# Two-layer block on one core: the context's additions, squares, scalings and turns among the first pieces of the odd layer's projection

## The edit

It moves work of the context stream, and it splits one wait in two. No instruction of arithmetic is added or taken away.

- VectorE's additions for the context, `comb` 4 to 7 of the last group, leave the place between the latent tiles' scalings and stand behind the splits of pieces (1,2) (4 and 5) and (1,3) (6 and 7).
- ScalarE's squares of tiles 2 and 3 stand behind the copies of (1,4) and (1,5); VectorE's scalings of them behind the splits of (1,5) and (1,6).
- TensorE's turns of the context stand behind piece (2,0); the two halves of its `stream_split` behind the splits of (2,3) and (2,6).
- In layer 0, `gated_out` copies all of the latent stream first, then the context's, with a signal `gated_x` behind the first; `combine` waits for `gated_x` before its first product, and for the rest before product 4.
- At the end of the experts VectorE waits for its own additions of the latent tiles only.

```diff
-CTX_TURNS = (1, 3)
+CTX_TURNS = (2, 0)
+CTX_ADDS, CTX_SQUARES, CTX_SCALES, CTX_SPLITS = {2: (4, 5), 3: (6, 7)}, {4: 2, 5: 3}, {5: 2, 6: 3}, {3: 0, 6: 1}
...
                 def combine(g):
 
                     b.drained(moe, (g, "gate"))
-                    b.drained(moe, (g, PER_GROUP - 1, "y"))
                     for n in range(2 * tiles):
                         t, c = n // 2, n % 2
+                        if n == 0 and streams == 2:
+                            pe.wait_ge(sem("gated_x"), (g + 1) * PER_GROUP)
+                        elif n == (2 * TT if streams == 2 else 0):
+                            b.drained(moe, (g, PER_GROUP - 1, "y"))
                         b.vacant("comb" + L, (g, n))
...
-            def stream_split(name, s, tok):
+            def stream_split(name, s, tok, halves=range(2)):
...
-                for half in range(2):
+                for half in halves:
...
-            square_sums(X, od_xn, 4, lambda t: x_done(act, 0, t), range(TT, 4))
             for what, c, t in odz_schedule():
                 if what == "w":
                     if not early_split("odz", c, t):
                         z_split("odz", c, t)
-                    if (c, t) == (CTX_TURNS[0], CTX_TURNS[1] + 2):
-                        stream_split("n1c", 1, 16)
+                    if c == 1 and t in CTX_SQUARES:
+                        square_sums(X, od_xn, 4, lambda t: x_done(act, 0, t), [CTX_SQUARES[t]])
+                    if c == 2 and t in CTX_SPLITS:
+                        stream_split("n1c", 1, 16, [CTX_SPLITS[t]])
...
+            def combine_add(layer, g, n):
+                name, t, c = f"comb{layer}", n // 2, n % 2
+                x = X[:, t, c * 512:(c + 1) * 512]
+                b.filled(name, (g, n))
+                if g:
+                    b.drained(name, (g - 1, n))
+                dve.tensor_tensor(x, x, bank(name, (g, n))[:, :], ALU.add).then_inc(frees(name, (g, n)), 1)
...
-                    for n in range(parts):
-                        for s in range(streams):
+                    for s in range(streams):
+                        for n in range(parts):
                             at, cols = n * rows + s * CAP, slice(n * yw, (n + 1) * yw)
                             ins = dve.tensor_tensor(moe_yst[rows_of, s, cols], bank(moe, (g, e, "y"))[at:at + CAP, 0:yw],
                                                     bc[rows_of, s if streams == 2 else 1, cols], ALU.mult)
-                    ins.then_inc(frees(moe, (g, e, "y")), 1)
...
+                        ins.then_inc(sem("gated_x") if s < streams - 1 else frees(moe, (g, e, "y")), 1)
...
                     elif what == "comb" and (layer, g) == (0, GROUPS - 1):
-                        combined(g, range(4))
-                        scaled(X, od_xn, 4, 12, [0])
-                        combined(g, range(4, 6))
-                        scaled(X, od_xn, 4, 12, [1])
-                        combined(g, range(6, 8))
+                        for n in range(2 * TT):
+                            combine_add(layer, g, n)
+                        scaled(X, od_xn, 4, 12, range(TT))
...
-                for t in range(tiles):
+                for t in range(TT):
                     x_done(dve, layer, t)
...
-            scaled(X, od_xn, 4, 12, range(TT, 4))
...
-                    if (c, k) == (CTX_TURNS[0], CTX_TURNS[1] + 2):
-                        stream_split("n1c", 1, 16)
+                    if c == 1:
+                        for n in CTX_ADDS.get(k, ()):
+                            combine_add(0, GROUPS - 1, n)
+                        if k in CTX_SCALES:
+                            scaled(X, od_xn, 4, 12, [CTX_SCALES[k]])
+                    if c == 2 and k in CTX_SPLITS:
+                        stream_split("n1c", 1, 16, [CTX_SPLITS[k]])
```

More of the change, by code:

```diff
@@ L2351, in gated_out, with combined @@
                                                     bc[rows_of, s if streams == 2 else 1, cols], ALU.mult)
-                    ins.then_inc(frees(moe, (g, e, "y")), 1)
[L2354 to L2362, removed]
+                        ins.then_inc(sem("gated_x") if s < streams - 1 else frees(moe, (g, e, "y")), 1)
+                def combined(g):
+                    for n in range(2 * tiles):
+                        combine_add(layer, g, n)
                 one_hot(0)
```

## The computation

```python
# end of layer 0: experts, for the latent tokens and for the context's
x_lat = x_lat + m_lat[5] * expert_choice_ffn(h_lat, router_w[0], exp_w1[0], exp_w3[0], exp_w2[0])
x_ctx = x_ctx + m_ctx[5] * expert_choice_ffn(h_ctx, router_w[0], exp_w1[0], exp_w3[0], exp_w2[0])
# layer 1
h_lat = rms_norm(x_lat, norm1_g[1]) * (1 + m_lat[1]) + m_lat[0]
h_ctx = rms_norm(x_ctx, norm1_g[1]) * (1 + m_ctx[1]) + m_ctx[0]
z_lat = h_lat @ w_in                       # 2208 columns
z_ctx = h_ctx @ w_in[:, :ODD_CTX_COLS]     # the first 288 columns only
```

## Baseline

| | us |
|---|---|
| median of 3 runs | 2293.16 (2292.86 to 2293.22) |
| the profiled execution, its own time | 2296.48 |
| its span, first to last instruction | 2294.3 |
| TensorE busy | 1991.0 (87%) |
| VectorE busy | 999.9 (44%) |
| ScalarE busy | 749.7 (33%) |
| mean share of the DMA engines over the span | 0.70 |

### One profiled run, no edit

One profiled execution on the slowest core, in us unless ns is written; L12 is line 12 of the kernel. 1 busy time (PEld: TensorE's weight loads), 2 busy tenths in 40 slices (PEclk: granted clock), 3 DMA queues, 4 the chain that ended last, 5 costly groups with the idle time before them and its releaser, 6 DMA issues.

```text
span 2294.3 us, 37940 instructions
## 1 busy us (share of the span) xinstructions
PE 1991.0 (87%) x16424; PEld 1482.6 (65%) x16424; DVE 999.9 (44%) x1904; ACT 749.7 (33%) x1336; POOL 11.7 (1%) x25
## 2 busy tenths in 40 slices
PE   5999999989897899765565757999999999999998
PEld 4777755444443667654443535878888878888887
DVE  3346522212221645411010104665576756556766
ACT  3354410000000546200000003665454456555544
POOL 0000000000000000000000000000000000000000
PEclk9999999999999999888787788999999999999999
DMA  9857479999999535599999996344555553355551
GB/s 393 336 220 305 174 298 428 427 428 426 428 427 427 208 114 210 228 427 426 427 425 426 426 427 272 147 147 153 203 195 184 184 183 115 143 184 201 197 199 55
DMA packets 46179, 643.79 MB, mean 281 GB/s; under 512 B 5264, under 2 KB 5536, under 8 KB 6592
## 3 DMA queue, kind: packets, MB, share of 16 engines
q1 hardware_dynamic: 43776, 628.75, 67.9%
q0 software_dynamic: 2240, 12.63, 1.4%
HBM read 640.31 MB, written 1.05 MB: 280 GB/s over the span
## 4 chain that ended last, share of the span: by engine, by line
PE 63%; DMA 30%; DVE 4%; ACT 2%; issue 1%; SPq 0%; DVEq 0%; ACTq 0%
PE bank L949 60%; DMA ring<-in_stream 30%; PE bank L957 3%; ACT weights_high L1680 0%; DVE weights_low L2680 0%; DVE arena L2780 0%; ACT tokens_high_low L2024 0%; DVE tokens_high_low L2692 0%; ACT ring L1863 0%; DVE ring L2429 0%; ACT arena L1713 0%; DVE tokens_low L2536 0%; ACT arena L1702 0%; DVE arena L2350 0%; ACT ring L1702 0%
## 5 line engine op out<-in xcount | busy, mean ns | idle before, releaser
L949 PE MATMUL bank<-ring,arena 128*32 128x128 f32 (+5 forms) x7716 | 629.8, 383 | 206.1 <-DMA ring<-in_stream 202.1
L949 PEld LDWEIGHTS bank<-ring,arena 128*32 128x32 f32 (+2 forms) x7716 | 370.8, 135 | 434.7 <-DMA ring<-in_stream 258.8
L2680 DVE TENSOR_TENSOR weights_low<-ring,weights_high 128x1024 fp32r<-128x1024 f32 (+2 forms) x288 | 343.3, 1193 | 258.1 <-ACT weights_high L1680 257.1
L1680 ACT ACTIVATE weights_high<-ring 128x1024 fp32r<-128x1024 f32 (+2 forms) x288 | 297.7, 1035 | 277.7 <-PE bank L949 255.0
L949 PE MATMUL bank<-weights_high,tokens_high_low 128*128 128x512 f32 x960 | 313.7, 398 | 7.0 <-DVE tokens_high_low L2692 4.5
L2340 DVE TENSOR_TENSOR arena<-arena,bank 128x256 f32<-128x256 f32 (+1 forms) x64 | 22.7, 354 | 446.8 <-PE bank L949 446.8
L949 PEld LDWEIGHTS bank<-weights_high,tokens_high_low 128*128 128x128 f32 x960 | 181.0, 189 | 52.2 <-issue 8.1
L1824 ACT ACTIVATE arena<-bank 128x256 f32<-128x256 f32 (+1 forms) x64 | 21.1, 330 | 574.9 <-PE bank L949 574.9
L1680 ACT ACTIVATE arena<-bank 128x256 f32<-128x256 f32 (+6 forms) x218 | 84.4, 414 | 360.4 <-PE bank L957 300.5
L949 PE MATMUL bank<-weights_low,tokens_high_low 128*128 128x512 f32 x480 | 187.9, 392 | 0.0
L2350 DVE TENSOR_TENSOR arena<-bank,arena 32x512 f32<-32x512 f32 (+1 forms) x128 | 70.9, 554 | 253.9 <-PE bank L949 252.6
(11 more groups left out here) (250 smaller groups left out, 2202.7 us busy)
## 6 DMA issues: line engine op xcount, KB each, us to landing
ring<-in_stream SPq DMA_DIRECT2D x298, 2048.0 KB, 21.3
arena<-in_stream POOLq DMA_DIRECT2D x7, 1024.0 KB, 9.4
x<-in_x_in SPq DMA_DIRECT2D x1, 2048.0 KB, 10.6
arena<-in_od_pack POOLq DMA_DIRECT2D x1, 1024.0 KB, 5.6
x<-in_stream POOLq DMA_DIRECT2D x1, 1024.0 KB, 13.3
arena<-in_gains POOLq DMA_DIRECT2D x2, 512.0 KB, 5.8
out<-arena SPq DMA_DIRECT2D x1, 1024.0 KB, 4.0
arena<-in_b_masks POOLq DMA_DIRECT2D x1, 896.0 KB, 9.7
```

The lines of the kernel that those rows point to most:

```text
L949: ins = pe.matmul(o, lhsT, rhs, start=start, stop=stop)
L1680: ins = act.activation(o, i, ACT.Copy)
L2680: dve.tensor_tensor(dst, whole, high.bitcast(F32), ALU.subtract).then_inc(sig, 1)
```

## A guess before measuring

TensorE was taken as the bound once the pieces come, so gains lie before 782.64 us. 2.65 + 1.69 + 2.74 = 7.08, less 0.5 and 0.6, by schedule 5.9: 2293.16 - 5.9 = 2287.3 us, range 2284.3 to 2290.0.

## Timing with the edit

About level: a run takes 0.35% less time than it did.

| | before | changed |
|---|---|---|
| median (us), 13 runs each on the same chips | 2294.84 (2290.42 to 2297.22) | 2286.75 (2282.93 to 2289.63) |
| span of the profiled execution | 2294.3 | 2285.1 |
| first `modrow1` matmul to combine's first | 3.55 | 3.56 |
| combine's first to the first `odz` product | 11.50 | 11.65 |
| first `odz` product to chunk 0's first | 32.49 | 26.26 |

The ratio is 0.9965, 95% interval 0.9957 to 0.9972: 8.0 us faster, between 6.4 and 9.9. The forecast was 5.9 us, 0.9974, outside that interval on the small side; the direction and the range of times held. The time itself, 2286.75 against a forecast of 2287.3, agrees better than the gain, and that is luck: the forecast started from three runs with a median of 2293.16, and the thirteen have 2294.84.

What follows compares the result with a forecast made beforehand.

Steps and rivals of the forecast that it cites:

- The gated copies cost and bring nothing: End of layer 0's experts: `modrow1` on TensorE covers the earlier latent copies; gain 0, up to 1.4 us without that cover.
- The first product stays: Start of the odd layer's input projection: moving context additions leaves the first `odz` product at 763.9 us; 0 to 0.1 us.
- The second stop and its slow stretch: TensorE before piece (1,2), 768.3 to 770.94 us, and the 1.2 GHz stretch behind it: both go, 2.65 and 1.69 us.
- the rival of a second slow stretch: Slow clock behind the turns or from 767.8 us gives back 1.69 us: 2289.0; chance 0.15 together with tighter interlocking.
- The third stop: TensorE before piece (1,6), 779.9 to 782.64 us, during the context's token split: goes, 2.74 us won.
- The new stops: TensorE waits for VectorE's splits behind context work: 0.5 us before (1,4), 0.6 us before (2,7).
- It moves with the projection, one for one: Layer 1's expert weight stream, DMA idle at 955 us, and all behind it start earlier by the projection's 5.9 us.
- The rule on transposes: Transposes don't count as TensorE clock activity, so a slow stretch could follow the context's turns; gain then 4.2 us.
- Slower: Rival: VectorE is the bound, context work stands unhidden ahead of the pieces; 2299.3 us, chance 0.03.
- no way to the end: Rival: the weight stream of layer 1's experts takes the gain back; 2293.2 us, chance 0.03.
- The range: Whole run: 8 in 10 between 2284.3 and 2290.0 us.
- the better case: Rival: later stretches meet TensorE's clock otherwise, or no stops remain; 2.8 us more, 2284.5 us, chance 0.10.

Runs made afterwards that it cites:

- e1: Kernel before with only the gated copies split by stream and combine waiting for the latent stream first; ratio 0.9998, combine to chunk 0 43.99 us.
- e9: e8 without the gated copies by stream, combine waiting for all four; `modrow1` to chunk 0 39.94 us, ratio 0.9956.
- e3: The changed kernel run again for a second trace; ratio 0.9965, combine to chunk 0 37.87 us.
- e2: Changed kernel without the gated copies by stream; ratio 0.9969 (0.9958 to 0.9980), combine to chunk 0 37.85 us.
- e5: Changed kernel with the context's additions, squares and scalings back in their old places, turns and token splits still late; combine to chunk 0 41.67 us, ratio 0.9987.
- e7: Changed kernel with 27 more matmuls (6.2 us, result overwritten) ahead of chunk 3's first; ratio 1.0006, chunk 0 to the DMA's start 165.0 us.
- e6: Changed kernel with both halves of the context's token split behind the split of (2,3); combine to chunk 0 38.90 us, ratio 0.9976.
- e4: The kernel before run again for a second trace; ratio 0.9994, combine to chunk 0 43.98 us.
- e8: Changed kernel with two of four `modrow1` products moved behind the latent turns, into the stop ahead of the first `odz` product; `modrow1` to chunk 0 38.71 us, ratio 0.9964.
- e11: e8 run again for a second trace; `modrow1` to chunk 0 38.72 us, ratio 0.9957.

## Looking back

### Why the prediction was right, and where it was off

**The gated copies cost and bring nothing.** Right: 3.56 us from `modrow1` to combine in e1 and in the change. The cover that I had named is the cover: with half of `modrow1` gone they bring 1.2 us locally (e9), where I had bounded it at 1.4.

**The first product stays.** Right to 0.15 us (11.50 before; with the change 11.65 in its first trace, 11.50 in e3 and 11.49 in e2).

**The second stop and its slow stretch, 2.65 + 1.69.** Right, and the rival of a second slow stretch didn't come: no clock under 1.00 behind 766 us. e5 prices the two together, with the additions, at 3.8 us of the 6.1, net of the stop ahead of (1,4).

**The third stop, 2.74.** Right: e5 keeps 2.3 of it, net of the stop ahead of (2,7).

**The new stops, 0.5 and 0.6.** Both at the places forecast, (1,4) and (2,7), and both smaller, 0.26 and 0.45. The first because VectorE's steps from split 2 to split 4 took 4.2 us back to back (765.19 to 769.39) where I had 4.4. The second because half 1 and the split behind it took 3.1 us (783.82 to 786.88) where I had laid 3.8 (785.3 to 789.1). Another size was wrong and worked the other way: I laid the 16 turns at 1.91 us, their busy time, where the next product starts 1.66 us behind them (776.51 to 778.17), so TensorE needs (2,7) sooner than I had it. The 7.08 us less 0.26 and 0.45 would be 6.4. The local gain measured is 6.1, where the forecast had 5.9; the 0.3 between 6.4 and 6.1 is not placed.

**It moves with the projection, one for one.** Right in kind: e7's 6.2 us of delay undid the whole gain. This is the term whose size is open, though: I carried the local gain over unchanged, and the measured one is 8.0 us (6.4 to 9.9). The first traces show 6.1 at the place and 0.5 between chunk 0 and the DMA's start (0.75 on the mean of three against three, where two of the old traces had one stretch more at 1.2 GHz). The rest no trace places, and it is less than what the intervals leave open (e2's reaches from 4.6 to 9.6 us). In the two first traces 0.4 of the 0.5 lie in the turns and router matmuls behind the second mixer, at 1.2 GHz in both, from another point on: from the last output's multiplication by its gate to the copy of the logits 8.35 us before (928.07 to 936.42) and 7.95 after (920.04 to 927.99). What puts the slow stretches there, and how many there are, stays open. e7 does not settle whether it matters that this work comes earlier: its trace speaks against it, its run time, with nothing left of the 8.0 us for 6.2 us of delay, does not.

**The rule on transposes** (the Trainium skill, "TensorE: Matmul & The Clock Gate", "Part 4: PE-mode transpose"), weighed at 4.2 us: no slow stretch followed the turns inside the running stretch (1.00 in 778 to 779), in any of the four traces of this order (the change, e2, e3, e7); here the rule cost nothing.

**Slower, or no way to the end:** neither. The context's work on VectorE found its room; e6 shows where it ends behind the turns, at about 3.6 us in one piece. **The range:** its lower end stands at 2284.3 where the better case adds up to 2284.5; nothing hangs on it.

### What to carry to other kernels

When TensorE waits for small pieces that two other engines prepare, count what stands ahead of each preparation in the order of its engine; work of a second stream that nobody needs yet belongs between the pieces, in portions shorter than what the buffers hide at that place (here 3.6 us behind the turns and 1.9 elsewhere; one portion of 5.0 cost 1.4, two of half that 0.45). Splitting a wait pays only if nothing else covers it: find what the waiting engine does until then, and move that first. Before a small difference is put down to a change, add up the time at the lower clock in both traces: in the same kernel 3.4 us more of it came with 0.5 us more time (before and e4). Compare stages by marks within the trace: those repeated to 0.1 us where whole runs spread over 7.

### What I had not expected

The same stop of TensorE, 1.5 us at 857 us in the same kernel on the same chip, was followed by some 3.4 us at 1.2 GHz in one execution and by none in another (e8 and e11). The slow stretch at the start of the projection, in contrast, came in all nine traces that leave the stop ahead of it at 2.7 us or more and in none of the four with 0.99 to 1.15 us; the one behind the second stop (2.5 to 2.65 us) came in all four traces that have this stop, and behind the third, at 2.7 us as long, it came in none of three. Between chunk 0 and the DMA's start the time at 1.2 GHz adds up to 13.7 us in some executions and to 17.1 us in others, of one and the same kernel too (before and e4).
